# Encoder block with product-key experts: gate bias added on VectorE, a new order of the mixing, and two hardware DMA queues for the dense experts' rows

### What does this kernel compute?

```python
h = rmsnorm(x, norm1_g)
q, k, v, u = split(h @ w_in)                    # x: 1024 tokens x 1024, f32
o_attn = windowed_gqa(q, k, v, sink_logits)     # 8 heads of 64, window 128
o_pool = pool_mixer(u, pool_w, pool_scale)
gates = sigmoid(h @ w_gate + b_gate)            # 1024 x 2048
merged = gates[:, 0] * (o_attn @ w_branch[0]) + gates[:, 1] * (o_pool @ w_branch[1])
x = x + merged @ w_out
h2 = rmsnorm(x, norm2_g)
scores = (h2 @ w_query) against sub_keys        # 8 heads x 2 x 128 keys
# top 16 of each half, top 16 of their 256 sums: 16 of 16384 experts for each head
x = x + sum(gelu(h2 . u_e) * share_e * v_e)     # over the 128 chosen experts e of each token
out = rmsnorm(x, norm_final_g)
```

### What does the change do?

- The gates' bias is no longer a matmul of a 4-row selector; `b_gate` is broadcast to all partitions and VectorE adds it when it empties the bank. ScalarE's sigmoid is one instruction over all 2048 columns, one step later.
- Gates move from `turns` to `b_dve`, so branches, gates and output share its two banks in the order of `bank_order`, and VectorE's adds stand between route steps. `merged` lies in the first half of `gates`.
- TensorE turns h2 before it attends, and turns merged one gate ahead of the output; gates are made in the order 2, 3, 0, 1.
- The fold's inputs have two buffers, and the first of them is loaded after the first part of w_in.
- The mixing's constants are loaded ahead of the streamed weights.
- In the dense experts SyncE's queue issues U rows alone; ScalarE's issues gate rows, and V rows in fours.

The diff, cut to its core (eight leading spaces taken off where there are as many; "..." marks what is left out):

```diff
             def load_fold(t):
-                if t:
-                    fold.filled(sp, t - 1, 3)
-                sp.dma_start(wqT_sb, w_query_t[rows(t), :].rearrange("p (s n) -> p s n", s=2)
-                             ).then_inc(fold_in, 16)
-                sp.dma_start(skT_sb, sub_keys_t[rows(t), :].rearrange("p (s n) -> p s n", s=2)
-                             ).then_inc(fold_in, 16)
+                if t > 1:
+                    fold.filled(sp, t - 2, 3)
+                sp.dma_start(wqT_sb[t % 2], w_query_t[rows(t), :].rearrange("p (s n) -> p s n", s=2)
+                             ).then_inc(fold_in[t % 2], 16)
+                sp.dma_start(skT_sb[t % 2], sub_keys_t[rows(t), :].rearrange("p (s n) -> p s n", s=2)
+                             ).then_inc(fold_in[t % 2], 16)
 
...
             sp.dma_start(gain[:, :], norm1_g.partition_broadcast(P)).then_inc(const_in, 16)
-            load_fold(0)
             for part, (at, n) in enumerate(IN_PARTS):
...
                              ).then_inc(win_in[part], 16)
+                if part == 0:
+                    load_fold(0)
             for t in range(1, TILES):
...
                 clear(t)
-                for c in range(2):
-                    fold_out(t, c)
+                if t:
+                    for c in range(2):
+                        fold_out(t, c)
                 bank = by_act.filled(act, t, Q)
...
                                      ACT.Copy).then_inc(by_act.free, 1)
+                if t == 0:
+                    for c in range(2):
+                        fold_out(t, c)
                 bank = by_act.filled(act, t, KV)
...
                 if c == 0:
-                    pe.wait_ge(fold_in, 32 * t + 32)
+                    pe.wait_ge(fold_in[t % 2], 32 * (t // 2) + 32)
                 bank = fold.claim(pe, t, c)
...
                         last = nc.tensor.matmul(bank[:, (2 * k + s) * P:(2 * k + s + 1) * P],
-                                                wqT_sb[:, s, at:at + P], skT_sb[:, s, :],
+                                                wqT_sb[t % 2][:, s, at:at + P],
+                                                skT_sb[t % 2][:, s, :],
                                                 start=True, stop=True)
...
                     last.then_inc(by_act.full, 1)
-                for c in range(2):
-                    fold_keys(t, c)
+                if t:
+                    for c in range(2):
+                        fold_keys(t, c)
                 by_act.emptied(pe, t, HT + 1)
                 project(t, by_act, Q, 0)
+                if t == 0:
+                    for c in range(2):
+                        fold_keys(t, c)
                 project(t, by_act, KV, 1)
...
 hit_by_key = hit.rearrange("p (n a) -> p n a", a=CK)
-merged = take(D)
 hT_now = take(D).rearrange("p (k n) -> p k n", k=KC)
-pick = take(4 * P).rearrange("p (c n) -> p c n", c=4)
-gate_bias = take(BANK)
+gate_bias = take(2 * D)
 cell = take(CELLS * CK, U32).rearrange("p (r n) -> p r n", r=CELLS)
...
 h2 = xres
+merged = gates[:, 0:D]
 mT = take(D).rearrange("p (k n) -> p k n", k=KC)
...
 GROUPS_OF = N_KEYS // PER
-stream_order, turn_order = [], []
+stream_order, turn_order, bank_order = [], [], []
 for i in range(TILES + 2):
-    now, before, routed = i < TILES, 1 <= i <= TILES, i >= 2
-    for kind, t, c in (("h2T", i - 2, 0), ("h2T", i - 2, 1), ("key", i - 2, 0), ("key", i - 2, 1),
-                       ("gate", i, 0), ("gate", i, 1), ("key", i - 2, 2), ("gate", i, 2),
-                       ("mT", i - 1, 0), ("mT", i - 1, 1), ("out", i - 1, 0), ("out", i - 1, 1),
-                       ("key", i - 2, 3), ("gate", i, 3)):
+    for kind, t, c in (("h2T", i - 2, 0), ("h2T", i - 2, 1), ("key", i - 2, 0),
+                       ("branch", i - 1, 0), ("branch", i - 1, 1), ("branch", i - 1, 2), ("branch", i - 1, 3),
+                       ("key", i - 2, 1), ("gate", i, 2), ("gate", i, 3), ("key", i - 2, 2),
+                       ("mT", i - 1, 0), ("mT", i - 1, 1), ("gate", i, 0), ("out", i - 1, 0), ("out", i - 1, 1),
+                       ("key", i - 2, 3), ("gate", i, 1)):
         if 0 <= t < TILES:
...
                 stream_order.append((kind, t, c))
-            if kind != "out":
+            if kind in ("gate", "out", "branch"):
+                bank_order.append((kind, t, c))
+            else:
                 turn_order.append((kind, t, c))
...
 turn_at = {what: n for n, what in enumerate(turn_order)}
+bank_at = {what: n for n, what in enumerate(bank_order)}
 
...
 a_act = Ring(psum[2:4], sem("a_act_full"), sem("a_act_free"), 10)
-b_dve = Ring(psum[4:6], sem("b_dve_full"), sem("b_dve_free"), 6)
+b_dve = Ring(psum[4:6], sem("b_dve_full"), sem("b_dve_free"), 2)
 turns = Ring(psum[6:8], sem("turns_full"), sem("turns_free"), 2)
...
 PTR, MIXEDT, OT = 0, 8, 9
-BRANCH, OUT = 0, 4
 EXPS = QH + 1
...
 
-        def load_gate_rows(c):
-            if c >= NG:
-                sp.wait_ge(gated_ready, c - NG + 1)
-            sp.dma_start(gate_rows[c % NG], gates_by_expert[rows(c), :]).then_inc(gate_rows_in[c % NG], 16)
-
-        def load_v(c):
-            if c >= NV:
-                v_ring.filled(sp, 0, SUMS * ((c - NV) // PER) + SUMS - 1)
-            sp.dma_start(v_rows[c % NV], peer_uv[rows(c), D:2 * D]).then_inc(v_in[c % NV], 16)
+        def first_rows():
+            for c in range(NG):
+                sp.dma_start(gate_rows[c], gates_by_expert[rows(c), :]).then_inc(gate_rows_in[c], 16)
+
+        def first_values():
+            for c in range(NV):
+                sp.dma_start(v_rows[c], peer_uv[rows(c), D:2 * D]).then_inc(v_in[c], 16)
 
...
 
+        sp.dma_start(band_sb, band).then_inc(mconst_in, 16)
+        sp.dma_start(sink[:, :], sink_logits.partition_broadcast(P)).then_inc(sink_in, 16)
+        sp.dma_start(pw_sb, pool_w.rearrange("g c d -> c g d")).then_inc(mconst_in, 16)
+        sp.dma_start(ps_sb[:, :], pool_scale).then_inc(mconst_in, 16)
+        load_hT(0)
         for n in range(SWITCH):
             load_stream(n)
-        load_hT(0)
-        sp.dma_start(sink[:, :], sink_logits.partition_broadcast(P)).then_inc(sink_in, 16)
-        sp.dma_start(band_sb, band).then_inc(mconst_in, 16)
-        sp.dma_start(pw_sb, pool_w.rearrange("g c d -> c g d")).then_inc(mconst_in, 16)
-        sp.dma_start(ps_sb[:, :], pool_scale).then_inc(mconst_in, 16)
-        sp.dma_start(pick[0:4, :, :], quarter.rearrange("k (c n) -> k c n", c=4)).then_inc(gate_bias_in, 16)
-        sp.dma_start(gate_bias[0:4, :], b_gate).then_inc(gate_bias_in, 16)
+        sp.dma_start(gate_bias, b_gate.partition_broadcast(P)).then_inc(gate_bias_in, 16)
         load_x(0)
...
             sp.wait_ge(scattered[t], 16 * HK)
-        for c in range(NG):
-            load_gate_rows(c)
-        for c in range(NU, N_KEYS):
-            load_u(c)
-            load_gate_rows(c)
-            if c >= NV:
-                load_v(c)
+        first_rows()
+        for g in range(GROUPS_OF):
+            for c in range(PER * g, PER * g + PER):
+                if c + NU < N_KEYS:
+                    load_u(c + NU)
             for s in range(1, SPARSE):
-                if c == chunk_at(s * TILE_PAIRS - 16):
+                if g == chunk_at(s * TILE_PAIRS - 16) // PER:
                     load_sparse(s)
-                if c == chunk_at(s * TILE_PAIRS + 20):
+                if g == chunk_at(s * TILE_PAIRS + 12) // PER:
                     store_sparse(s - 1)
...
 
-        def output(t):
+        def turn_merged(t):
             for c in range(2):
...
                 last.then_inc(turns.full, 1)
+
+        def output(t):
             turns.emptied(pe, 0, turn_at["mT", t, 1])
             for c in range(2):
-                bank = b_dve.claim(pe, t, OUT + c)
+                bank = b_dve.claim(pe, 0, bank_at["out", t, c])
                 weights = streamed("out", t, c)
...
         def gate(t, c):
-            if c == 0:
+            if c == 2:
                 pe.wait_ge(hT_in, 16 * t + 16)
-                if t == 0:
-                    pe.wait_ge(gate_bias_in, 32)
             weights = streamed("gate", t, c)
-            bank = turns.claim(pe, 0, turn_at["gate", t, c])
-            nc.tensor.matmul(bank[:, :], pick[0:4, c, :], gate_bias[0:4, :], start=True, stop=False)
+            bank = b_dve.claim(pe, 0, bank_at["gate", t, c])
             for k in range(KC):
                 last = nc.tensor.matmul(bank[:, :], hT_now[:, k, :], weights[:, k, :],
-                                        start=False, stop=(k == KC - 1))
-            last.then_inc(turns.full, 1)
+                                        start=(k == 0), stop=(k == KC - 1))
+            last.then_inc(b_dve.full, 1)
 
...
             now, before, routed = i < TILES, 1 <= i <= TILES, i >= 2
+            if routed:
+                turn_h2(i - 2)
             if now:
...
             if routed:
-                turn_h2(i - 2)
                 score(i - 2, 0)
...
             if now:
```

(116 more changed lines are left out.)

### Where does the old version spend its time?

One profiled execution on the slowest core, in us unless ns is written; L12 is line 12 of the kernel. 1 busy time (PEld: TensorE's weight loads), 2 busy tenths in 40 slices (PEclk: granted clock), 3 DMA queues, 4 the chain that ended last, 5 costly groups with the idle time before them and its releaser, 6 DMA issues.

```text
span 3157.8 us, 24718 instructions
## 1 busy us (share of the span) xinstructions
PE 2905.1 (92%) x7592; PEld 1368.9 (43%) x7592; DVE 2249.0 (71%) x4394; ACT 545.5 (17%) x1465; POOL 1354.2 (43%) x1083
## 2 busy tenths in 40 slices
PE   6886989889899897999999999989999999999997
PEld 4553544444444443444444444434444444434443
DVE  0001134978879658898888888878878878878888
ACT  2222222221221221111111111111111111211112
POOL 1010002677777765034454444534544434444543
PEclk9887999898998999999999999999999999999998
DMA  7778658576675677579999999999999999999997
GB/s 287 297 259 298 201 177 282 163 217 198 188 245 168 198 213 242 215 286 398 396 406 412 396 415 402 395 403 363 385 406 391 400 397 360 391 400 373 405 404 283
DMA packets 361699, 1003.71 MB, mean 318 GB/s; under 512 B 36888, under 2 KB 209560, under 8 KB 292960
## 3 DMA queue, kind: packets, MB, share of 16 engines
q0 software_dynamic: 94496, 555.81, 43.7%
q1 hardware_dynamic: 250560, 412.77, 38.1%
q10 hardware_dynamic: 16512, 33.55, 2.7%
HBM read 937.02 MB, written 65.01 MB: 317 GB/s over the span
## 4 chain that ended last, share of the span: by engine, by line
PE 59%; DMA 15%; DVE 11%; SPq 2%; issue 2%; ACT 2%; DVEq 0%; ACTq 0%
PE bank L943 26%; DMA region<-in_peer_u_t 14%; PE bank L930 13%; PE bank L922 7%; PE bank L909 4%; PE bank L890 3%; PE bank L872 1%; PE bank L825 1%; PE bank L807 1%; PE bank L920 1%; DVE region L1225 1%; SPq L681 1%; DVE nmax L1147 1%; DVE region L1339 1%; DVE region L1336 1%
## 5 line engine op out<-in xcount | busy, mean ns | idle before, releaser
L790 POOL DMA_INDIRECT region<-in_peer_uv,chosen x512 | 816.1, 1594 | 1061.6 <-DVE region L1393 864.0
L930 PE MATMUL bank<-region 128*128 128x512 f32 x2048 | 907.4, 602 | 59.8 <-DMA region<-in_peer_u_t 53.7
L943 PE MATMUL bank<-region 128*128 128x512 f32 x2048 | 884.1, 592 | 0.0
L775 POOL DMA_INDIRECT expert_gate_scratch<-region x512 | 508.2, 992 | 484.9 <-DVE region L1344 275.8
L1393 DVE SCALAR_TENSOR_TENSOR region<-region,coef 128x1024 f32<-128x1024 f32 x512 | 655.7, 1281 | 9.2
L930 PEld LDWEIGHTS bank<-region 128*128 128x128 f32 x2048 | 392.4, 193 | 569.7 <-issue 553.7
L1378 DVE CUSTOM_DVE_ANT_0 region<-region 128x1024 f32<-128x1024 f32 x512 | 606.7, 1218 | 30.3 <-DMA region<-in_peer_uv,chosen 30.0
L943 PEld LDWEIGHTS bank<-region 128*128 128x128 f32 x2048 | 389.1, 190 | 489.8 <-issue 488.4
L909 PE MATMUL bank<-region 128*128 128x512 f32 x512 | 235.4, 615 | 44.5 <-ACT region L1025 42.3
L1055 ACT ACTIVATE gelu<-dots 128x2 f32<-128x2 f32 x256 | 52.1, 204 | 1173.6 <-DVE dots L1378 1173.5
L1410 DVE TENSOR_TENSOR region<-region 128x512 f32<-128x512 f32 x128 | 88.3, 690 | 210.9 <-ACT region L1063 210.8
(11 more groups left out here) (140 smaller groups left out, 1849.7 us busy)
## 6 DMA issues: line engine op xcount, KB each, us to landing
region<-in_w_gate SPq DMA_DIRECT2D x64, 1024.0 KB
region<-key_weight_scratch SPq DMA_DIRECT2D x64, 1024.0 KB
region<-in_peer_uv SPq DMA_DIRECT2D x128, 512.0 KB, 17.8
region<-in_peer_u_t SPq DMA_DIRECT2D x128, 512.0 KB, 21.1
expert_gate_scratch<-region ACTq DMA_DIRECT2D x8, 4096.0 KB, 21.3
region<-in_w_out SPq DMA_DIRECT2D x32, 1024.0 KB
region<-expert_gate_scratch SPq DMA_DIRECT2D x128, 256.0 KB, 23.7
region<-in_bias_table SPq DMA_DIRECT2D x8, 1538.0 KB, 8.7
```

Source lines behind the costliest of these rows:

```text
L775: pool.indirect_dma_start(gates_of, bass.IndirectOffsetOnAxis(cell[:, r % CELLS, at:at + 1], 0), cell_gate[:, r % CELLS, at:at + 1], None) ...
L790: pool.indirect_dma_start(rows_uv[:, n % RING, :], None, peer_uv[:, :], bass.IndirectOffsetOnAxis(chosen[:, n:n + 1], 0)).then_inc(rows_in ...
L930: last = nc.tensor.matmul(bank[:, 0:DT], u_rows[c % NU][:, k, :], h2T_dense[:, k, :], start=(k == 0), stop=(k == KC - 1))
L943: last = nc.tensor.matmul(bank[:, :], a_rows[c % NA][:, t * P:(t + 1) * P], v_rows[c % NV][:, half * BANK:(half + 1) * BANK], start=(q == ...
```

### What were the times without the change?

| | |
|---|---|
| time, median of 3 runs | 3170.26 us (3145.49 to 3171.2) |
| profiled execution: own time, span | 3159.64 us, 3157.8 us |
| TensorE (PE) busy | 2905.1 us, 92% |
| VectorE (DVE) busy | 2249.0 us, 71% |
| GpSimd (POOL) busy | 1354.2 us, 43% |
| ScalarE (ACT) busy | 545.5 us, 17% |
| DMA | 1003.71 MB, mean 318 GB/s |
| chain that ended last | PE 59%, DMA 15%, DVE 11% |

### Did it help?

The changed kernel takes 2995.06 us (median of 4 runs, 2992.41 to 2997.12) against 3161.3 us of the kernel before in all its runs (3145.49 to 3171.2).

The account below looks back on a forecast made before the run. TensorE was taken to bound all three stages, VectorE close behind. Savings of 22 + 36 + 25 + 5 + 30 = 118 us off the profiled 3159.64 us gave 3042 us, stated as 3045; range 3000 to 3105 us.

Parts of the forecast that it names:

- the prediction had 66: Mixing: 36 us for six steady tiles, 25 us for startup and first two tiles, 5 us for the last two.
- The dense stage: 30 us predicted: Dense-expert stage: U rows alone in SyncE's queue are issued earlier, saving 30 of TensorE's 53.7 us of waits.
- the discount: Dense-expert stage: DMA already busy 0.96 and shared with sparse experts' rows, so only 30 of 53.7 us counted.
- The mechanism named: Dense-expert stage: U loads stand in SyncE's queue behind V loads waiting for the group before; 53.7 us of waits.
- The projection: 22 us predicted: Waits for the sub keys, 29.1 us, should nearly go with two buffers: 22 us counted.
- some 10 us off: Startup: the wait of L816 should shrink by some 10 us.
- The tail: End of the mixing: 5 us counted for the last two tiles, beside 6 us for each of six steady tiles.
- The four tiles in the steady state: 6 us each predicted: Steady mixing tiles: coupled more tightly to VectorE, so 6 us saved each instead of 10, 36 us for six.
- its three places: Steady tiles: third branch matmul, second gate and first output each wait some 5 us for a bank VectorE empties.
- the waits before the output (25.1 us): Mixing: the wait for the turned merged tile, 25.1 us, loses its cause as other matmuls stand between.
- The rival of the prediction: Emptying shared banks outweighs gains per tile; four V loads at once land late for L943: about 3200 us; slower 0.04.

### Why was the prediction wrong: the direction held, three terms of the sum did not?

The measured gain was 162.8 us of span (166 us of time); the prediction summed to 118 us and gave 3045 us, and 2995.06 us lies just under its range of 3000 to 3105 us. The main causes of the gain were loads that TensorE no longer waits for: 62.1 us in the dense-expert stage and 43.3 us in the projection. The mixing gave 57.4 us where the prediction had 66, but in other tiles than it said. Its errors partly cancelled, and that was luck: the dense stage and the projection gave 53.4 us more than predicted, the other parts of the mixing 14 us more, and the four steady tiles 22.6 us less.

**The dense stage: 30 us predicted, 62.1 us measured.** The failed step was the discount. The prediction read the DMA share of 0.95 to 0.96 as a limit and granted 30 of the 53.7 us of waits for U rows. The stage then moved the same bytes (704 and 706 MB) at 392 GB/s instead of 378, and the waits fell to 6.0 us. With the loads issued as before and all else kept, the kernel took 3065.16 us and the waits were 60.6 us again. The second failed part of this step was the clock, priced at nothing: behind seven of the 22 waits for U rows inside the stage, waits of 2.5 to 7.7 us, the next 16 matmuls took 8.60 to 10.03 us, where they took 7.1 us behind the other 15 (at 2058.9 us 8.80 us at a granted clock of 0.81, at 1439.3 us 7.10 us at 1.00). The U matmuls took 602 ns in the mean before and 597 after, 13.9 us over 2048 matmuls (907.4 against 893.5 us busy). From the first U matmul to the end TensorE's idle time before U matmuls fell from 58.9 to 10.0 us, since the 6.0 us for U rows stand ahead of that first matmul, and its busy time from 1781.3 to 1767.6 us. That is all of the 62.1 us (62.6, less some 0.5 us by which the end behind the last matmul was longer).

VectorE now waits for the gathered rows, 211.5 us in all against 30.0 us before, and hardly any more for ScalarE behind the U matmuls (31.7 against 210.8 us). The gathered rows are 15% of the chain that ended last. Yet TensorE waited only 10.0 us in the stage, all for ScalarE, so shorter gathers could win little there; no run tried it.

The mechanism named was right in one half. A U load stood in SyncE's queue behind a V load that waited for the group before, and then took over 20 us to land. What helped is the order: with gate, U and V rows all on SyncE's queue, but in the new order, the kernel took 2988.95 us, though a U load still took 22.9 us to land. ScalarE's queue gave nothing more, although it cut that landing to 9.2 us; with it VectorE waited 211.5 us for gathered rows, and with one queue 107.0 us. By the Trainium skill ("DMA: Bandwidth & Descriptors", section "Issuing engines are not separate DMA queues") DMAs from different engines run on the same 16 engines and interleave, and issuing from several saves only issue time; by that rule no gain comes from the second queue, and the run with one queue agrees.

**The projection: 22 us predicted, 43.3 us measured.** The prediction priced the double buffer of the sub keys and query weights by its waits alone, 29.1 us with a discount. With one buffer again the projection took 45.5 us longer, of which 27.2 us were waits and 17.0 us more busy time of TensorE. Behind such a wait the fold's 16 matmuls (which make the one weight of query weights and sub keys) took 3.78 us at a granted clock of 0.50, the level of 1.2 GHz, instead of 1.95 us at 1.00, that of 2.4 GHz. TensorE's busy time in the projection was 201.3 us before and 185.6 us after with the same 744 matmuls. So the gain is the waits of 29.1 us and 15.7 us of TensorE's clock (0.91 granted before and 0.97 after), less 1.5 us of other idle time. The Trainium skill ("TensorE: Matmul & The Clock Gate", section "Part 1: The HAM clock gate") says that the clock is throttled by default and activity releases it; the trace agrees, as the slow matmuls are those behind an idle time of 4 us, where those behind other matmuls are not slow.

**The start and the first two mixing tiles: 25 us predicted, 28.2 us measured.** This step held. A wait of 17.0 us for a small constant (pool_scale) behind the large weights is gone, where the prediction took some 10 us off, and in these tiles, where VectorE has little to do, TensorE's work comes off the time one for one. With the bias as a matmul again the first tile was 20.2 us longer (12.4 us of it the wait for the bias's own load) and the second 5.0 us. The third tile is still bound by TensorE: it fell from 120.5 to 104.1 us where 6 us were predicted, and the bias matmuls put back cost it 5.0 us. The tail, with the last tile, gave 11.4 us where 11 were predicted; no run took it apart.

**The four tiles in the steady state: 6 us each predicted, 0.4 us measured.** This is the step that was wrong in kind. The prediction had priced the waits for the two shared banks, and two of its three places were right: 7.2 us before the third branch, 10.7 us before the first output, none before the second gate. It took the waits before the output (25.1 us) for gone; they are 56.7 us. It then still subtracted 6 us, as if TensorE set the end. VectorE does: for 100 of the 129.6 us of one tile the chain stays on it. With VectorE's work cut by 23 us a tile (a comparison of chosen experts left out), three of the four tiles fell to 109.2 us; the fourth took 128.4 us, with a wait of 22.4 us for the scattered gates. With the same work but the gates' banks emptied some steps earlier, the tile fell to 125.2 us, and the kernel took 2974.21 us. So what was taken from TensorE there came back as its waits for VectorE; the bias matmuls, put back, cost 1.4 us a steady tile although they take 4.8 us (38.7 us in eight tiles).

The rival of the prediction, that V loads in fours would land late, did not come: no idle time stands before the V matmuls.

The dense stage was shorter still in two other kernels, by 7.5 us in the one with the bias matmuls (1793.8 us) and by 11.4 us in the one with all loads in one queue in the new order (1789.9 us). Both had less busy time of TensorE than the 1767.6 us of the changed kernel (1761.1 and 1761.8 us) and shorter waits inside the stage than its 10.0 us (9.2 and 4.8 us). Why ScalarE kept TensorE waiting longer in the changed kernel stays open.

### What carries over to other kernels?

A load that needs nothing can be late because it is queued behind one that waits: order the issues by when their waits end, and only then think of a second queue. Price a recurring wait of TensorE at the wait plus the slower matmuls that the trace shows behind it, and read a DMA share near 1 as a limit only if the bandwidth cannot rise. When two engines are both over 80% busy in a stage, taking work from one moves the bound to the other: follow the chain of one period before giving a tile its share of the gain, and try it by cutting the second engine's work.

### What was not expected of the hardware?

A share of DMA busy time of 0.95 left room: the 378 GB/s of the dense stage became 392 GB/s at a share of 0.97, and 394 GB/s with one queue. A wait of 4 us before 16 short matmuls cost another 1.8 us in them alone, at a granted clock of 0.50. A queue of its own cut the landing of a 512 KB load from 22.9 to 9.2 us in the median and made the kernel no faster.
